# One row pitch of 2,304 bytes for the high and low halves of the activation tables

**Trace summary.** How to read it: one execution, slowest core, us unless ns; L and a number is a source line. 1 busy time by engine, 2 the same in 40 slices (tenths; PEclk the granted TensorE clock), 3 DMA queues, 4 the chain that set the end, 5 groups by cost and what they waited for, 6 DMA issues and landing times.

```text
span 1936.7 us, 49691 instructions
## 1 busy us (share of the span) xinstructions
PE 1907.4 (98%) x17624; PEld 1880.7 (97%) x17624; DVE 1306.5 (67%) x2462; ACT 1054.5 (54%) x1970; POOL 148.4 (8%) x270
## 2 busy tenths in 40 slices
PE   9999999999999999999999999999999999999996
PEld 8999999999999999999999999999999999999996
DVE  7887677655665665666688776676565665666666
ACT  6556566544555554545555565664356555545554
POOL 1121110001000000000011111110100000000000
PEclk9999999999999999999999999999999999999998
DMA  7655766546666656565656656755566666666664
GB/s 240 186 161 176 215 199 194 181 133 180 192 208 181 189 173 184 178 184 178 182 179 182 174 174 211 220 175 166 152 193 184 209 190 177 178 182 180 178 184 159
DMA packets 186476, 356.49 MB, mean 184 GB/s; under 512 B 21136, under 2 KB 21616, under 8 KB 186320
## 3 DMA queue, kind: packets, MB, share of 16 engines
q1 hardware_dynamic: 178128, 326.03, 56.2%
q0 software_dynamic: 8192, 28.26, 4.7%
HBM read 341.58 MB, written 12.62 MB: 183 GB/s over the span
## 4 chain that ended last, share of the span: by engine, by line
PE 89%; DVE 4%; ACT 3%; DMA 2%; issue 1%; SPq 0%; DVEq 0%; ACTq 0%
PE acc L1595 28%; PE acc L1596 28%; PE acc L1597 27%; DMA raw<-w_stream 2%; DVE wlo L985 2%; ACT whi L616 1%; DVE wide L1008 1%; DVE share L1066 0%; PE side L1656 0%; PE side L1836 0%; PE side L1864 0%; DMA x<-x_in 0%; PE side L1868 0%; ACT act_hi L621 0%; DVE share L1328 0%
## 5 line engine op out<-in xcount | busy, mean ns | idle before, releaser
L985 DVE TENSOR_TENSOR wlo<-raw,whi 128x512 fp32r<-128x512 f32 x1219 | 832.5, 695 | 481.4 <-ACT whi L616 472.9
L616 ACT ACTIVATE whi<-raw 128x512 fp32r<-128x512 f32 x1219 | 754.9, 629 | 643.8 <-PE acc L1597 507.9
L1595 PE MATMUL acc<-act_hi,whi 128*128 128x264 f32 x3328 | 961.5, 289 | 5.3 <-DVE wlo L985 4.1
L1597 PE MATMUL acc<-act_hi,wlo 128*128 128x264 f32 x3328 | 943.5, 284 | 0.0
L1596 PE MATMUL acc<-act_lo,whi 128*128 128x264 f32 x3328 | 943.1, 283 | 0.0
L1595 PEld LDWEIGHTS acc<-act_hi,whi 128*128 128x128 f32 x3328 | 627.3, 188 | 13.9 <-DVE wlo L985 8.9
L1596 PEld LDWEIGHTS acc<-act_lo,whi 128*128 128x128 f32 x3328 | 628.1, 189 | 0.8
L1597 PEld LDWEIGHTS acc<-act_hi,wlo 128*128 128x128 f32 x3328 | 625.0, 188 | 0.0
L1595 PE MATMUL acc<-y_hi,whi 128*128 128x264 f32 x1536 | 439.5, 286 | 1.1 <-DVE wlo L985 1.0
L1596 PE MATMUL acc<-y_lo,whi 128*128 128x264 f32 x1536 | 435.9, 284 | 0.0
L1597 PE MATMUL acc<-y_hi,wlo 128*128 128x264 f32 x1536 | 434.9, 283 | 0.0
(11 more groups left out here) (290 smaller groups left out, 1112.1 us busy)
## 6 DMA issues: line engine op xcount, KB each, us to landing
raw<-w_stream SPq DMA_DIRECT2D x1220, 256.0 KB, 2.8
state<-ret_in POOLq DMA_DIRECT2D x8, 512.0 KB, 5.5
share<-vrow_out POOLq DMA_DIRECT2D x8, 512.0 KB, 5.9
s_ret<-state POOLq DMA_DIRECT2D x8, 512.0 KB, 4.6
state<-gdn_in POOLq DMA_DIRECT2D x8, 512.0 KB, 5.4
share<-drow_out POOLq DMA_DIRECT2D x8, 512.0 KB, 4.9
s_gdn<-state POOLq DMA_DIRECT2D x8, 512.0 KB, 4.8
x<-x_in SPq DMA_DIRECT2D x4, 528.0 KB, 6.7
```

What stands on the lines that cost most here:

```text
L616: sc.activation(whi[:, s, :], raw[:, s, :], ACT.Copy).then_inc(hi_ready, 1)
L985: ve.tensor_tensor(wlo[:, s, :], raw[:, s, :], whi[:, s, :].bitcast(F32), ALU.subtract).then_inc(lo_ready, 1)
L1595: mm(acc[bank][:, 0:N], w_h, hi[:, k0 + k, :], start=first and k == 0, stop=False)
L1597: op = mm(acc[bank][:, 0:N], w_l, hi[:, k0 + k, :], start=False, stop=last and k == UK - 1)
```

**Starting point.**

- median of 3 timed runs: 1938.47 us (1937.89 to 1941.29)
- profiled execution, its span: 1936.7 us
- PE (TensorE matmul) busy: 1907.4 us, 98%
- PEld (weight load) busy: 1880.7 us, 97%
- DVE (VectorE) busy: 1306.5 us, 67%
- ACT (ScalarE) busy: 1054.5 us, 54%
- POOL (GpSimd) busy: 148.4 us, 8%
- DMA: 356.49 MB, mean 184 GB/s
- granted TensorE clock, 200 to 1400 us: 0.98 to 1.00 of full speed in each 200 us
- TensorE waiting for the vector engine's low half: 5.1 us in total

**Reference program.**

```python
h = _rms_norm(x, norm_g)
z = h @ w_in                                   # 2048 -> 14*512 + 8 + 4*2048
...                                            # z split; y_ret, y_gdn, y_sc, y_pool
ys = jnp.stack([y_ret, y_gdn, y_sc, y_pool], axis=2)
proj = jnp.einsum('btnc,ncd->btnd', ys, w_branch)
gates = jax.nn.sigmoid(merge_logits.reshape(Bn, T, N_BRANCH, D_MODEL))
merged = jnp.sum(gates * proj, axis=2)
out = x + merged @ w_out
```

**Modification.** Each table's two halves become one tensor whose beginning is a multiple of 256 bytes. A row of it has 576 floats (2,304 bytes, nine times 256): 264 of the high half, 264 of the low half, and 48 unused. A lead of 56 floats (224 bytes) stands ahead of `act`, one of 16 floats (64 bytes) ahead of `y`. So, within 256 bytes, all high rows of `act` begin at 224 and all low rows at 0; those of `y` at 64 and 96. No instruction is added or taken away in the program's text. The tensors that are allocated later stand at other addresses.

```diff
+ROW = 576
...
-        act_hi = sb("act_hi", [KT, N], F32R)
-        act_lo = sb("act_lo", [KT, N], F32R)
-
-        y_hi = sb("y_hi", [KT, N], F32R)
-        y_lo = sb("y_lo", [KT, N], F32R)
+
+
+        def high_low(name, lead):
+
+            both = ctx.enter_context(nc.sbuf_tensor(name, [P, lead + KT * ROW], F32R, align_bytes=256))
+            both = both[:, lead:lead + KT * ROW].rearrange("p (a n) -> p a n", n=ROW)
+            return both[:, :, 0:N], both[:, :, N:2 * N]
+
+        act_hi, act_lo = high_low("act", 56)
+        y_hi, y_lo = high_low("y", 16)
         wide = sb("wide", [KT, N])
```

**Estimate beforehand.** The prediction took TensorE to bound the kernel wherever the change acts; 12 us saved on its products gave 1,926 us, and allowing for a place only partly quick it said 1,928 us, between 1,918 and 1,941.

**Effect.** About level: a run takes 0.29% more time than it did.

The changed kernel took 1944.61 us (1941.31 to 1946.13, ten runs) against 1938.67 us (1936.99 to 1941.29, ten runs) for the kernel before: a ratio of 1.0029, 95% interval 1.0020 to 1.0038. It is slower by about 0.3%, and lies above the range that was given.

The account below looks back on a forecast made before the run.

Parts of the forecast that it names:

- TensorE's products bound the kernel, and their distance is the measure: On the three product lines: 14,592 products of 264 columns, each costing its distance to the next start, 120.8 ns.
- The slow distances recur every eight rows, so they come from the address: In TensorE's product stream: slow intervals return 24 products later, when rows 1,056 bytes apart stand at the same place within 256 bytes.
- A place is quick or slow by itself, so a fixed quick place gives 120.0 ns on every product: For the streamed activation rows: if the chosen fixed places are all quick, each product costs 120.0 ns in place of 120.8.
- The price of it: Saving over all products on TensorE's path: 0.83 ns x 14,592 = 12 us, which gives 1,926 us.
- The way to the other side: Fixed places among the slow ones, or low half 32 bytes from high worse: 0.8 ns per product, 1,950 us; slower 0.14.

**Why the prediction was wrong.**

The main cause: with the new layout a product on `act` starts 122.00 ns before the next one, where it was 120.98 ns, and some 9,690 such distances make 9.9 us more; products on `y` took 0.13 ns less each, 0.6 us together. What sets the distance is the place within 256 bytes of the streamed activation row against the place of the weight rows that TensorE loads beside it, and the change put `act` (high rows at 224, low rows at 0, weights at 128) on a pair of bad places. Shown by four runs: with `act` moved to 64 and 96, and nothing else changed, the distance was 120.78 ns and the kernel took 1936.06 us, 0.9977 times the kernel before (0.9965 to 0.9988); with the weights moved by 160 bytes and `act` left alone it was 120.63 ns; with both moved by 160 it was 121.97 ns again, and the kernel 1.0037 times the kernel before (1.0023 to 1.0051), with long stretches at 121.67 and 121.70 ns where the changed kernel has 121.67 and 121.68; with `act` alone put back to the old layout it was 120.89 ns, and the kernel took 0.9976 times the kernel before (0.9960 to 0.9993), part of which is `y`'s, at 120.46 ns.

Point by point:

- *TensorE's products bound the kernel, and their distance is the measure.* Right. The chain that ended last gave 84% of the span to the three product lines after the change, the other engines' work took as long as before, and of seven kernels timed against the one before, the five whose time differed clear of noise all differed in the direction of their distances.
- *The slow distances recur every eight rows, so they come from the address.* Right. In the kernel before, the three products of an `act` row took 357 ns together for rows that began at 224, 361 ns at 64 and 370 ns at 96, and the same again eight rows later.
- *A place is quick or slow by itself, so a fixed quick place gives 120.0 ns on every product.* This is the step that failed. By those sums 224 and 0 were quick places (357 and 359 ns for three), and 64 with 96 a mediocre pair; held fixed they turned out the other way round, 366 ns for three products on `act` and 362.5 ns on `y`. In the drifting layout both halves of a row stood at one place and the next row 32 bytes further; a row's cost there belongs to that sequence. And the place counts against the weights: the run with the weights alone moved shifted `act` by -1.37 ns and `y` by +0.57 ns, though neither had moved within 256 bytes.
- *The price of it: 0.83 ns x 14,592 = 12 us.* Mis-sized as well. The forecast took 120.0 ns from eight distances that lay between two longer distances of 0.13 us. Fixed places did reach it, but only in some stretches: in the changed kernel the products on `y` ran at 120.0 ns in the first layer's output projection and at 120.75 ns in the second layer's, at the same places. On the mean of a table the best fixed places that the runs showed, 120.5 to 120.8 ns, are 0.2 to 0.5 ns below the drifting layout's 121.0 ns, which would make 3 to 7 us on all products. The drifting rows were already near the good end; a fixed place had more to lose (up to 122.1 ns) than to win.
- *The way to the other side*, given a chance of 0.14 for any slower outcome, named fixed places that are slow themselves, with 0.8 ns on every product and 1,950 us. That is what happened, on two thirds of the products and by 1.0 ns. Its second half, that a low row 32 bytes from its high row is worse, did not: `y` has that distance, and so had `act` at 64 and 96, and both ran at 120.8 ns, no slower than the 121.0 ns of the drifting layout.

The Trainium skill, "SBUF — State Buffer", section "Who interferes with whom", gives TensorE two SBUF read ports, one for the streamed operand and one for weight loads, "independent", and says that TensorE never waits on anyone there. The traces differ by a small amount: moving only the weights changed the distance of products on `act`, which kept its place, by 1.37 of 122.00 ns. The measurement decides; the page's reading is off here by about one per cent.

What stays open: by which mechanism the two places meet was not taken apart, and which other pairs of places are good was not mapped; high and low rows at one and the same fixed place, as each row of the drifting layout had them, were not run. The distances below 140 ns, which hold no wait, give +9.3 us for the change and the times +5.9 us. In the profiled executions, of which the changed kernel's was the slowest of its ten (1946.13 us), the products' first start to last start grew by 7.0 us, because the longer distances, which hold a wait or other work, held 2.3 us less. With `act`'s low rows alone at 96 they held 0.3 us less, and the stretch grew by 10.8 us where the distances gave 11.0. What makes the longer distances vary from kernel to kernel was not tested.

**What to carry to other kernels.**

Where a stream of matmuls sets the time, measure the distance between starts over some hundred of them, not the busy time of one: a per cent is visible there that the groups of the profile's page don't show. Before operands are put on fixed places within 256 bytes, know that the layout that drifts through the places gave 121.0 ns here, while a fixed one gave whatever its pair with the weights' place gave, from 120.5 to 122.1 ns; try two or three leads and look at the distances, and try them again when a tensor ahead of the weights changes size. Don't read the quality of a fixed place from the rows of a layout that drifts.

**What the runs showed of the hardware.**

In this kernel the address of a weight tile is part of the cost of a matmul that streams from another tile: moving the weights by 160 bytes took a product of 264 columns from 122.0 to 120.6 ns on one table and from 120.8 to 121.4 ns on another. The last of these is not the noise of one profile: `y` had 120.5 to 121.0 ns in the five kernels with the weights not moved, and 121.40 and 121.43 ns in the two with them moved.

At one and the same place a stretch may settle on one of two distances. Products on `y` in the first layer's output projection, 669 distances without a wait, first in the changed kernel, then with `act` at 64, `y` and the weights being the same in both:

```profile
893.31 0.29 PE L1603 MATMUL acc<-y,wlo 128*128 128x264 f32 x1
...
973.60 0.28 PE L1603 MATMUL acc<-y,wlo 128*128 128x264 f32 x1
```

```profile
885.25 0.28 PE L1604 MATMUL acc<-y,wlo 128*128 128x264 f32 x1
...
966.03 0.28 PE L1604 MATMUL acc<-y,wlo 128*128 128x264 f32 x1
```

That is 80.29 us or 120.0 ns each, and 80.78 us or 120.7 ns each. With `act` put back to the old layout it was 120.0 ns too. Products on `act` showed the same two values where `act` stood against the weights as `y` does here: with the weights alone moved, a stretch of 442 distances in the first layer ran at 120.0 ns and one of 370 in the second at 120.8. What picks one of the two wasn't tested; it blurs comparisons of tables at this pair of places by up to 0.7 ns, for `y` about 3 us of the kernel's time. None of these long stretches came below a mean of 120.0 ns for 264 columns. The Trainium skill, "TensorE: Matmul & The Clock Gate", section "Back-to-back issue gap", gives N / 2.4 + 2.5 ns as the gap of a single matmul of N columns alone, an estimate of 112.5 ns here. It adds that in a stream of weight loads and matmuls this under-counts at small N and over-counts at large N. The trace's 120.0 ns is 7.5 ns above the estimate.
